# A hybrid encoder block on one core: gathered expert rows for a quarter of the tokens, and overlapped stage hand-overs

### What does this kernel compute?

```python
merged = (gates[:, :, 0] * (o_hg @ w_up_hg) + gates[:, :, 1] * (o_dil @ w_up_dil)
          + gates[:, :, 2] * (o_mem @ w_up_mem))
x = x + merged @ w_out
...
# peer_ffn: expert_idx and gate are (512, 8, 16), from top-16 of top-16 + top-16 scores
u_sel = expert_u[idx]
a = jnp.einsum('tkd,td->tk', u_sel, xs)
hid = jax.nn.gelu(a, approximate=False) * g
return jnp.einsum('tk,tkd->td', hid, expert_v[idx])
```

### Which lines change?

For the last 128 tokens (one of four tiles) the second expert product is no longer part of the dense one. Each of the 128 tokens sits on a partition; for each of its 128 chosen experts e an indirect DMA from GpSimd gathers the 8 KB value row of every token (1 MB in all), another indirect DMA has gathered the 128 GELU values (4 bytes each), and VectorE adds row times hidden value into four PSUM banks. The rows must lie contiguous in DRAM, so SyncE copies `w_v` (134 MB) from DRAM to DRAM in 256 pieces of 512 KB between the weight loads of the mixer stages; the written runs are 512 bytes. The dense product covers 384 tokens, over four PSUM banks instead of two, and the gate matrix is built for 384 tokens (96 rounds of one-hot products instead of 128). VectorE's loop over the sub-blocks is written out instead of looped. Ahead of the last sub-block the sum is copied, turned by 16 transposes and added to `y`.

Apart from that, at each stage's start the first two chunks are interleaved by halves, so each input tile that arrives serves the first half of both chunks before the second half's tiles are waited for; the last recurrence head and the last merge tile are written out, and the splitting of the next stage's input is placed inside them.

```diff
-U_1, U_2, U_3, U_B, U_C = 24, 8, 8, 64, 24
+U_1, U_2, U_3, U_B, U_C = 24, 8, 8, 48, 40
 TB = 32
-NTB = T // TB
+TD = T - P
+NTB = TD // TB
+NE = NK * NK
+HID_BLOCK = 32
+ROW_BUFS = 3
+ROW_LAG = 3
...
+def gathers_at():
+    at = {}
+    for e in range(P):
+        at.setdefault(1 + e if e < HID_BLOCK else 33 + (3 * (e - HID_BLOCK)) // 2, []).append(("act", e))
+    for e in range(P):
+        at.setdefault(36 + (3 * e) // 2, []).append(("row", e))
+    return at
...
# SyncE
+            row_pieces = v_rows.rearrange("(jb jl i) (kt d) -> jb kt i jl d", jl=HT, i=P, d=P)
+            def stream_and_move(w, first, pieces):
+                for n in range(w.shape[0]):
+                    s = n % 4
+                    sp.wait_ge(w_lo_made, first + n - 3)
+                    sp.dma_start(raw[s][:], w[n]).then_inc(w_loaded[s], 16)
+                    if n < len(pieces):
+                        q = pieces[n]
+                        if q >= 4:
+                            sp.wait_ge(v_moved[q % 4], 16 * (q // 4))
+                        sp.dma_start(row_pieces[q // KT, q % KT], w_v[q]).then_inc(v_moved[q % 4], 16)
...
# GpSimd
+            def gather_act(e):
...
+                nc.gpsimd.indirect_dma_start(act_sparse[:, e:e + 1], None, act_values,
+                                             bass.IndirectOffsetOnAxis(act_index[:, e:e + 1], 0))\
+                    .then_inc(act_in[e // HID_BLOCK], 16)
+            def gather_row(e):
...
+                if e >= ROW_BUFS:
+                    pool.wait_ge(rows_added, e - ROW_BUFS + 1)
+                nc.gpsimd.indirect_dma_start(rows[:, e % ROW_BUFS], None, v_rows,
+                                             bass.IndirectOffsetOnAxis(v_index[:, e:e + 1], 0))\
+                    .then_inc(rows_in[e % ROW_BUFS], 16)
+            for q in range(2 * NK):
+                m = 2 * C_V + 4 + q
+                if m < HALVES:
+                    pool.wait_ge(w_hi_made, m + 1)
+                    nc.gpsimd.tensor_tensor(wlo[m % 4][:], raw[m % 4][:], whi[m % 4][:], ALU.subtract)\
+                        .then_inc(w_lo_made, 1)
+                for what, e in GATHERS.get(q, []):
+                    (gather_act if what == "act" else gather_row)(e)
...
# VectorE
+            def add_row(e):
+                dve.wait_ge(rows_in[e % ROW_BUFS], 16 * (e // ROW_BUFS) + 16)
...
+                    V.scalar_tensor_tensor(y_sparse, rows[:, e % ROW_BUFS], hid_sparse[:, e:e + 1], y_sparse,
+                                           ALU.mult, ALU.add).then_inc(rows_added, 1)
...
-                    V.tensor_tensor(y[:, x], y[:, x], acc[x % 2][:], ALU.add).then_inc(y_added, 1)
+                    V.tensor_tensor(y[:, x, 0:TD], y[:, x, 0:TD], bank[x % 4][:, 0:TD], ALU.add).then_inc(y_added, 1)
...
+                    for e in rows_added_at(q):
+                        add_row(e)
...
# TensorE
+            def first_pair(n, ready, **operands):
+                for x, u, halves in ((0, 0, 1), (0, 1, 0), (1, 0, 2), (1, 1, 1)):
+                    chunk_half(n + u, 0, 2, x, halves=halves, ready=None if u else ready, **operands)
...
-                    if not (first and x < 2):
-                        pe.wait_ge(y_added, KT * s + (x - 1))
+                    if not (first and x < 4):
+                        pe.wait_ge(y_added, KT * s + (x - 3))
...
-                    half(m, (2 * C_V + x) % 4, acc[x % 2][:], list(range(8)), 8 * par, True, True,
+                    half(m, (2 * C_V + x) % 4, bank[x % 4][:, 0:TD], list(range(8)), 8 * par, True, True, width=TD,
```

More of the change, by code:

```diff
@@ L149, with rows_added_at @@
 PREPARED_AT = [0, 2, 4, 6, 8, 10, 12, 13]
+def gathers_at():
[5 more added lines that the diff above has]
+    return at
+GATHERS = gathers_at()
+def rows_added_at(q):
+    return [e for what, e in GATHERS.get(q - ROW_LAG, []) if what == "row"]
 def key_tiles(g, tt):
@@ L287, in encoder_block_kernel @@
         hg_out = sem("hg_out")
-        mix_in = [sem(f"mix_in{b}") for b in range(3)]
+        mix_in = [sem(f"mix_in{b}") for b in range(2)]
         mix_hi = sem("mix_hi")
@@ L319, in encoder_block_kernel @@
         result_out = sem("result_out")
+        v_moved = [sem(f"v_moved{b}") for b in range(4)]
+        sparse_index = sem("sparse_index")
+        act_in = [sem(f"act_in{b}") for b in range(P // HID_BLOCK)]
+        rows_in = [sem(f"rows_in{b}") for b in range(ROW_BUFS)]
+        rows_added = sem("rows_added")
+        sparse_saved = sem("sparse_saved")
+        sparse_turned = sem("sparse_turned")
         squared = [sem(f"squared{r}") for r in range(4)]
@@ L458, in encoder_block_kernel @@
         y = a(KT, T)
-        gsb = a(2, NTB, 4 * TB)
-        agb = a(4, T)
-        htmp = a(2, T)
+        rows = a(ROW_BUFS, D)
+        htmp = a(2, TD)
+        gsb = early_b[:].rearrange("p a b -> p (a b)").rearrange("p (r b x) -> p r b x", r=2, b=NTB)
+        agb = tab[:, 0:4 * TD].rearrange("p (a b) -> p a b", a=4)
+        saved = rows[:, 0]
+        per_token = [tab[:, 4 * TD + P * k:4 * TD + P * k + P] for k in range(5)]
+        v_index, act_index = (per_token[k].bitcast(U32) for k in range(2))
+        gate_sparse, act_sparse, hid_sparse = per_token[2:5]
         mxs = small[:, 0:8]
@@ L726, in _ @@
                     n = C_H + N_HGC + x // 2
-                    ahead(n, i, N_H, x % 2)
+                    final = last and x == 2 * N_HG_GATES - 1
+                    if not final:
+                        ahead(n, i, N_H, x % 2)
                     if x % 2:
@@ L759, in _ @@
+                        sqrt_table()
+                    if final:
+                        for k in range(2):
+                            mix_high(k)
+                        hd.wait(act, "ms", i)
+                        ha.done(A.activation(hr, hr, ACT.Sqrt), "sqrt")
+                        ahead(n, i, N_H, x % 2)
                     if x % 2:
                         gate_store(n, i, N_H, g % 2, i * N_HG_GATES + (N_MEM_GATES + DIL_S * N_DIL_GATES + g))
-                hd.wait(act, "ms", i)
@@ L762, in _ @@
[L762 to L779, removed]
+                if not last:
+                    hd.wait(act, "ms", i)
+                    ha.done(A.activation(hr, hr, ACT.Sqrt), "sqrt")
+                    hd.wait(act, "o2", i)
+                    act.dma_start(mix_dram[HG + MH + i], hres).then_inc(hg_out, 16)
@@ L780, in _, with mix_high @@
+            def mix_high(k):
+                if k in (0, HT):
+                    act.wait_ge(mix_in[k // HT], 32 if k == 0 else 16)
+                if k == KT - 1:
+                    hd.wait(act, "o2", HG - 1)
+                A.activation(xhi[:, k], mix_tile(k), ACT.Copy).then_inc(mix_hi, 1)
+            with act.Fori(0, HG - 1) as i:
+                hg_head(i)
+            hg_head(HG - 1, True)
+            for k in range(2, KT):
+                mix_high(k)
             for b in range(2):
@@ L959, in sub_block @@
                     if isinstance(s, int) and s == 15:
+                        if x == 0:
+                            act.wait_ge(rows_added, P)
+                            for c in range(4):
+                                A.activation(saved[:, T * c:T * c + T], bank[4 + c], ACT.Copy).then_inc(sparse_saved, 1)
                         if x < KT - 4:
@@ L1201, in _, with hg_head @@
             V.memset(hst, 0.0).then_inc(pads_zero, 1)
-            with dve.Fori(0, HG) as i:
+            def hg_head(i, last=False):
                 hd.done(V.tensor_copy(hpar, lbt[:, i]), "par")
@@ L1300, in _ @@
                 hp.wait(dve, "nm", i)
-                hd.done(V.tensor_scalar(hr, bank[3][:], 1.0 / P, EPS, ALU.mult, ALU.add), "ms")
+                hd.done(V.tensor_scalar(hr, bank[7][:], 1.0 / P, EPS, ALU.mult, ALU.add), "ms")
+                if last:
+                    for k in range(4):
+                        mix_low(k)
                 ha.wait(dve, "sqrt", i)
-                hd.done(V.reciprocal(hr, hr), "rcp")
+                if last:
+                    for p in range(TT):
+                        ins = V.reciprocal(hr[:, P * p:P * p + P], hr[:, P * p:P * p + P])
+                        mix_low(TT + p)
+                    hd.done(ins, "rcp")
+                else:
+                    hd.done(V.reciprocal(hr, hr), "rcp")
@@ L1313, in _ @@
                 dve.wait_ge(mix_hi, k + 1)
-                V.tensor_tensor(xlo[:, k], early(k) if k < HT else late[:, k - HT], xhi[:, k], ALU.subtract)\
-                    .then_inc(mix_lo, 1)
+                V.tensor_tensor(xlo[:, k], mix_tile(k), xhi[:, k], ALU.subtract).then_inc(mix_lo, 1)
+            with dve.Fori(0, HG - 1) as i:
+                hg_head(i)
+            hg_head(HG - 1, True)
+            for k in range(HT, KT):
+                mix_low(k)
             dve.wait_ge(mix_lo, KT)
-            dve.wait_ge(hg_out, 16 * HG + 16)
@@ L1318, in _ @@
             bg_v = prm[:, P_BG:P_BG + N_GATE].rearrange("p (b j) -> p b j", b=3)
[L1319 to L1335, removed]
```

(123 more changed lines are left out.)

116 lines of the change are left out of this document (88 added, 28 removed).

### What did one profiled run look like?

One profiled execution on the slowest core, in us unless ns is written; L12 is line 12 of the kernel. 1 busy time (PEld: TensorE's weight loads), 2 busy tenths in 40 slices (PEclk: granted clock), 3 DMA queues, 4 the chain that ended last, 5 costly groups with the idle time before them and its releaser, 6 DMA issues.

```text
span 4859.2 us, 62646 instructions
## 1 busy us (share of the span) xinstructions
PE 4759.3 (98%) x21848; PEld 3943.2 (81%) x21848; DVE 1997.8 (41%) x3463; ACT 1403.1 (29%) x1808; POOL 2023.4 (42%) x844
## 2 busy tenths in 40 slices
PE   6999999999999999999999999999999999999998
PEld 6878788888878778888888888888788888888886
DVE  6231434443354339920066666610234334343424
ACT  5232333333344332223222222222222222222222
POOL 5323234444434444444444434344444444444442
PEclk9999999999999999999999999999999999999999
DMA  5222233323345332333344444453544444444442
GB/s 189 96 68 84 80 106 103 101 99 106 100 144 169 130 108 91 106 122 122 119 143 164 142 164 149 158 194 122 164 139 146 150 139 147 143 145 148 139 130 87
DMA packets 251748, 626.36 MB, mean 129 GB/s; under 512 B 20128, under 2 KB 86048, under 8 KB 248992
## 3 DMA queue, kind: packets, MB, share of 16 engines
q1 hardware_dynamic: 118656, 432.07, 27.4%
q10 hardware_dynamic: 133024, 193.38, 11.6%
HBM read 533.09 MB, written 92.27 MB: 129 GB/s over the span
## 4 chain that ended last, share of the span: by engine, by line
PE 87%; DVE 1%; DMA 0%; ACT 0%; issue 0%; POOL 0%; ACTq 0%; DVEq 0%; POOLq 0%
PE bank L1526 28%; PE bank L1527 28%; PE bank L1528 28%; PE bank L1837 1%; PE bank L1687 1%; DVE arena L1052 0%; PE bank L1783 0%; DMA arena<-mix_scratch 0%; PE bank L1721 0%; DVE x_lo L1473 0%; DMA arena<-gate_matrix_scratch 0%; PE bank L1733 0%; DVE arena L1467 0%; ACT x_hi L575 0%; PE bank L1737 0%
## 5 line engine op out<-in xcount | busy, mean ns | idle before, releaser
L508 POOL TENSOR_TENSOR w_lo<-w_raw,w_hi 128x1024 fp32r<-128x1024 f32 x824 | 2006.8, 2437 | 2779.0 <-ACT w_hi L532 2779.0
L1526 PE MATMUL bank<-x_hi,w_hi 128*128 128x512 f32 x6464 | 2534.7, 392 | 31.3 <-DVE x_lo L1314 10.5
L1527 PE MATMUL bank<-x_lo,w_hi 128*128 128x512 f32 (+1 forms) x6592 | 2558.8, 388 | 0.0
L1528 PE MATMUL bank<-x_hi,w_lo 128*128 128x512 f32 x6464 | 2519.9, 390 | 0.0
L532 ACT ACTIVATE w_hi<-w_raw 128x1024 fp32r<-128x1024 f32 x824 | 872.0, 1059 | 2011.1 <-PE bank L1528 1972.3
L1526 PEld LDWEIGHTS bank<-x_hi,w_hi 128*128 128x128 f32 x6464 | 1216.8, 188 | 289.5 <-issue 30.1
L1527 PEld LDWEIGHTS bank<-x_lo,w_hi 128*128 128x128 f32 x6592 | 1243.3, 189 | 245.4 <-issue 1.4
L1528 PEld LDWEIGHTS bank<-x_hi,w_lo 128*128 128x128 f32 x6464 | 1215.4, 188 | 255.0
L1494 DVE TENSOR_TENSOR arena<-arena,bank 128x512 f32<-128x512 f32 x256 | 176.0, 688 | 848.3 <-PE bank L1528 848.3
L1441 DVE TENSOR_REDUCE arena<-bank 128x256 f32<-128x512 f32 x256 | 165.2, 688 | 376.4 <-PE bank L1837 376.4
L1467 DVE TENSOR_TENSOR arena<-arena 128x512 f32<-128x512 f32 x128 | 260.3, 2034 | 26.3 <-DMA arena<-gelu_scratch 18.8
(11 more groups left out here) (211 smaller groups left out, 2130.6 us busy)
## 6 DMA issues: line engine op xcount, KB each, us to landing
w_raw<-w_u SPq DMA_DIRECT2D x256, 512.0 KB, 3.5
w_raw<-w_v SPq DMA_DIRECT2D x256, 512.0 KB, 3.5
w_raw<-w_in SPq DMA_DIRECT2D x200, 512.0 KB, 3.5
gate_matrix_scratch<-arena ACTq DMA_DIRECT2D x16, 2048.0 KB, 7.3
arena<-gate_matrix_scratch ACTq DMA_DIRECT2D x32, 1024.0 KB, 7.7
arena<-gelu_scratch ACTq DMA_DIRECT2D x128, 256.0 KB, 3.6
gelu_scratch<-arena ACTq DMA_DIRECT2D x102, 256.0 KB, 2.0
w_raw<-w_up SPq DMA_DIRECT2D x32, 512.0 KB, 3.5
```

What stands on the lines that cost most here:

```text
L508: nc.gpsimd.tensor_tensor(wlo[s][:], raw[s][:], whi[s][:], ALU.subtract).then_inc(w_lo_made, 1)
L1526: M.matmul(out, whi[s][:, k], h, start=f, stop=False)
L1527: M.matmul(out, whi[s][:, k], l, start=False, stop=False)
L1528: ins = M.matmul(out, wlo[s][:, k], h, start=False, stop=e)
```

### What were the times without the change?

| what | value |
|---|---|
| median of the runs | 4862.68 us |
| profiled execution's own time | 4860.99 us |
| its span | 4859.2 us |
| mean granted TensorE clock | 0.992 of full speed |
| busy in the span: TensorE / GpSimd / VectorE / ScalarE | 4759.3 / 2023.4 / 1997.8 / 1403.1 us |
| 3500 to 4000 us (dense second product): TensorE busy, matmuls | 500.00 us, 2208 |
| the same stretch: VectorE / GpSimd busy | 184.22 / 225.64 us |
| the same stretch: DMA share of 16 engines, rate | 0.46, 144 GB/s |
| 500 to 1000 us (mixer projections): DMA share, rate | 0.30, 99 GB/s |
| load of one 1024 KB piece of the gate matrix, in 512-byte runs: issue to landing | 7.7 us |
| load of one 512 KB piece of `w_v`: issue to landing | 3.5 us |

### Did it help?

The edit saved 7.2% of the run time.

The kernel with the change takes 4511.76 us (median of four runs, 4508.90 to 4515.92), the kernel before 4862.35 us (4861.61 to 4864.88): a ratio of 0.9281, interval 0.9269 to 0.9293, 350.6 us less. The forecast was 4540 us, between 4480 and 4635.

What follows compares the result with a forecast made beforehand. The prediction took TensorE, busy for 98% of the span, to bound the kernel. Its terms summed as 4863 - 328 (matmuls) - 15 (one-hot rounds) - 18 (hand-overs) + 35 (DMA) + 3 (transposes, tail) = 4540 us, between 4480 and 4635.

Steps and rivals of the forecast that it cites:

- A 384-column matmul costs 0.173 us: Dense second product: a line through 256 and 512 columns gives 0.173 us; 6144 matmuls save 0.053 us each, about 328 us.
- The dropped one-hot rounds: Gate matrix building: 32 dropped rounds of one-hot matmuls, 4 x 0.12 us each, save 15 us.
- The hand-overs: TensorE's waits at hand-overs: perhaps 18 us saved, of which the wait at the merge's first product is up to 10.5.
- The copy of the value weights: Mixer stage: copying `w_v` in 512-byte runs, about 3 us each, fits beside each half of over 5.4 us, barely.
- VectorE has room: Dense second product: a row's add takes some 2.7 us every 1.5 halves; all VectorE work about 3.5 of 4.16 us per half.
- DMA is tightest: Dense second product: 1.42 MB per half at 324 GB/s takes 4.4 us, above 4.16; over 190 halves some 35 us.
- GpSimd has 1.7 us left per half: Dense second product: 4.16 - 2.44 = 1.7 us per half for up to 1.33 gathers, whose issue no row prices.
- The feared end: Dense second product: at 3.5 us per gather issue, halves take 5.9 us, kernel near 4960 us; chance of slower 0.04.
- The gathers' term: Dense second product: DMA traffic including gathered rows exceeds a half's time over 190 halves, adding some 35 us.
- transposes with the tail: Added transposes and the tail: 3 us more.

### Why was the prediction right?

The main cause of the measured 351 us is the width of the matmuls. The second expert product is 6144 matmuls back to back on an engine that was busy 98% of the span; at 384 columns they start 0.1729 us apart instead of 0.2264. With the product put back to 512 columns, and all else of the change kept, the kernel took 4830.7 us (one run), 319 us more than with the change. The forecast had this term right to 1 us of 329; its price for the gathers rested on the wrong resource.

Point by point:

- **A 384-column matmul costs 0.173 us, from a line through 256 and 512 columns, which saves 328 us.** Right: 0.1729 us measured, 6144 x (0.2264 - 0.1729) = 329 us. The 512-column starts that the prediction read, 2601 to 2603 us, lie in the first expert product and not in the second, but the distance is the same there (2208 matmuls in 500 us). The stage itself fell by 317.7 us, from 1397.6 to 1079.9; 10 of the missing 11 are the gathers.
- **The dropped one-hot rounds save 15 us.** Right: the stage that holds them, with the rest of the first expert product, fell by 17.0 us.
- **The hand-overs save 18 us.** Too much: everything ahead of the first expert product fell by 10.7 us. The wait at the merge went from 10.5 to 5.5 us and that at the output projection from 6.0 to 4.4; interleaving splits these waits (two became six, one became five) but doesn't remove them, probably since the tiles still come at the pace at which they are split.
- **The copy of the value weights fits beside the mixer stage.** Right, and with more room than "barely": the DMA share from 700 to 1300 us went from 0.31 to 0.61, and TensorE was busy for all 600 us in both, with 2851 matmuls in each. A copy took 5.1 us from issue to landing, though, where the prediction reckoned with about 3; half of the gate matrix's 7.7 us for twice the bytes is 3.9.
- **VectorE has room, at about 3.5 us per half.** Right on average: a row's add took 2.35 us where 2.7 were allowed for, and VectorE was busy 145 of 200 us, 3.0 us per half. With all gathers and adds left out the kernel took 4504.9 us, and with the 128 row gathers and their adds, but no value gathers, 4504.6. That VectorE can be late all the same, waiting for GpSimd, was not in the prediction; see the last point.
- **DMA is tightest and costs 35 us.** This is the step that failed. It priced the bytes at 324 GB/s, the rate at full share of the queue that brings the weights, and its sum doesn't give 35 either: 4.4 less 4.16 us over 190 halves is some 42 to 46. With the change the core moved 348 GB/s over 200 us at a share of 0.96, without a wait of TensorE; at that rate the 1.42 MB of a half take 4.08 us, just within its 4.15. With a quarter of each row fetched the share fell to 0.66 and the time did not move (4515.4 us). What the gathers really cost is 7 us of the time (10 us of the stage in the trace), all of it gone when the value gathers alone were left out. The Trainium skill, "DMA: Bandwidth & Descriptors", section "Where 436 GB/s comes from", puts the limit of one core between HBM and SBUF at about 358 GB/s; the trace is near it, at 334 to 348 in windows of 200 us; one window of 40 us (4200 to 4240) moved 365, and there the measurement decides.
- **GpSimd has 1.7 us left per half for up to 1.33 gathers, at a price that no row gave.** Here the room nearly ran out. An issue took 0.99 to 1.05 us, and pauses of 0.16 and 0.30 us go with it. The timeline of GpSimd in the kernel after, over three halves (a group "x2" is two halves with no gather between them):

```profile
3627.13 1.10 POOL L592 DMA_INDIRECT constants<-gelu_scratch,constants  x1 [0.15 <-issue]
3628.53 0.94 POOL L602 DMA_INDIRECT arena<-expert_rows_scratch,constants  x1 [0.30 <-issue]
3629.48 2.41 POOL L610 TENSOR_TENSOR w_lo<-w_raw,w_hi 128x1024 fp32r<-128x1024 f32 x1
3632.05 1.10 POOL L592 DMA_INDIRECT constants<-gelu_scratch,constants  x1 [0.16 <-issue]
3633.46 1.07 POOL L602 DMA_INDIRECT arena<-expert_rows_scratch,constants  x1 [0.31 <-issue]
3634.55 4.76 POOL L610 TENSOR_TENSOR w_lo<-w_raw,w_hi 128x1024 fp32r<-128x1024 f32 x2
3639.47 1.10 POOL L592 DMA_INDIRECT constants<-gelu_scratch,constants  x1 [0.16 <-issue]
```

From 3627.13 to 3639.47 us it does three halves' work in 12.34 us, without a rest; TensorE takes 3 x 24 x 0.1729 = 12.45. That is 99% of the room in these three halves. Over all of 3575 to 4165 us, where both kinds are issued, GpSimd is busy or in such a pause for 95% and waits for `w_hi` most of the rest. The feared end, a slower kernel at 3.5 us per issue, was a factor of three away.

  But GpSimd was not what TensorE waited for. After the start of the product its pauses are five, 7.0 us together, each ahead of one of the 16 sub-blocks, where it needs the last of eight low parts from VectorE (`x_lo`, what is left of gate times GELU after rounding). This is the end of the longest, ahead of 3886.10 us:

```profile
3881.61 2.34 DVE L1652 SCALAR_TENSOR_TENSOR banks<-arena,constants,banks 128x2048 f32<-128x2048 f32 x1
3883.20 2.35 POOL L610 TENSOR_TENSOR w_lo<-w_raw,w_hi 128x1024 fp32r<-128x1024 f32 x1 [0.37 <-ACT w_hi L624]
3884.34 1.64 DVE L1627 TENSOR_TENSOR x_lo<-arena,x_hi 128x384 fp32r<-128x384 f32 x1
```

  TensorE stopped at 3883.39. The `w_lo` of its next half was done by 3880.33, but VectorE was adding a row and began the low part only at 3884.34; and this took 1.64 us instead of 0.55, ending 0.43 us after GpSimd's subtraction. In four of the five pauses the low part so ends 0.42 to 0.43 us after a subtraction. (The profile puts the weight loads' idle time in these pauses down to `w_lo`, 8.6 us, since that landed shortly before; the program waits there for an earlier one.) So a term was missing from the prediction: VectorE has to wait for GpSimd's subtractions to end. That it comes too late because GpSimd is nearly full fits all the runs, but no run varied this alone.

The forecast of 4540 us was 28 us too long. The gathers' term was 25 us too large in the trace (35 against 10), and the hand-overs, 7 us too large, worked the other way. One-hot rounds (17 us, not 15), matmuls (329, not 328) and transposes with the tail (some 2, not 3) came out 4 us better than forecast. The last 6 us are no step of the sum: the profiled execution was the slowest of four, 4 us above the median, and the kernel before stood 2 us lower in its trace than the forecast took it. That the errors partly cancelled is luck.

The 7 us of the gathers are gone when the value gathers are left out, and they arise only where both kinds are issued; leaving out the row gathers alone was not tried. How the value gathers cause them is settled in part. The pauses end with VectorE's low part, held back beside GpSimd's subtraction, and they stay when rows land early. A fill of 0.96 us in place of each value gather cost next to nothing (4505.9 us), and a subtraction of 1.02 us cost more than the gathers do (4521.9 us), so no 4-byte transfer is needed for such pauses. Whether the transfers add to them was not separated.

### What carries over to other kernels?

When one engine is busy for the whole span, price the change first by the distance between two starts at the new shape; a line through two shapes in the trace gave it to 1% here. Then divide each helper's work by the new, shorter period: one that was idle for half of it, like GpSimd here, can be full after the change, and an operation's issue belongs in that sum with its pauses. Helpers that each have room on average can still be late together: ask which of them waits out which. A DMA share near one is no proof of a limit: look whether TensorE loses matmuls in the stretches where it stands there.

### What did the runs show of the hardware?

**An operation between two SBUF operands waits out one of GpSimd's.** VectorE's product of gate and GELU, 384 columns, takes 0.55 us by itself (the mean with no gathers at all), and 2.23 us where it meets the making of `w_lo`. The timeline of the kernel after:

```profile
3875.58 4.75 POOL L610 TENSOR_TENSOR w_lo<-w_raw,w_hi 128x1024 fp32r<-128x1024 f32 x2
...
3878.53 2.23 DVE L1621 TENSOR_TENSOR arena<-constants,early_mix_or_one_hots 128x384 f32<-128x384 f32 x1
...
3880.68 0.54 DVE L1671 TENSOR_TENSOR arena<-arena,banks 128x384 f32<-128x384 f32 x1
```

GpSimd's pair ends at 3880.33, and the product 0.43 us later. The add of a PSUM bank (L1671) keeps its 0.55 us in every run. The Trainium skill, "SBUF — State Buffer", section "SBUF: two separate sides", calls the ports that the two engines share an exclusive lock, which a VectorE operation with two SBUF inputs needs only against a GpSimd operation that reads SBUF. The trace agrees: of VectorE's products and low parts in the dense second product, the 45 that began while GpSimd ran a fill, which reads nothing, took 0.55 us each, and the 32 that began in a subtraction as long averaged 0.99 us. It fits that the subtraction costs more: it follows `w_lo` without a pause, and in that kernel a low part beside two `w_lo` and a subtraction took 6.43 us (at 3748.53 us) and TensorE waited 5.3 us. Beside the issue of a gather the median is 0.55 us, as alone.

**A wait of 2.7 us cost about 1.6 more in clock.** After TensorE's longest wait in the dense product, three matmuls take 0.96 us for a while, 0.32 each, as at the lower of the two clock levels (1.2 GHz; 384 columns are 0.32 us there), and then 0.52 again. The timeline of the kernel after, every third matmul, and the window around it:

```profile
3886.10 0.44 PE L1697 MATMUL banks<-x_hi,w_hi 128*128 128x384 f32 x1 [2.71 <-DVE x_lo L1627]
3886.87 0.53 PE L1697 MATMUL banks<-x_hi,w_hi 128*128 128x384 f32 x1
3887.83 0.53 PE L1697 MATMUL banks<-x_hi,w_hi 128*128 128x384 f32 x1
3888.79 0.53 PE L1697 MATMUL banks<-x_hi,w_hi 128*128 128x384 f32 x1
3889.75 0.44 PE L1697 MATMUL banks<-x_hi,w_hi 128*128 128x384 f32 x1
3890.37 0.33 PE L1697 MATMUL banks<-x_hi,w_hi 128*128 128x384 f32 x1
3890.89 0.33 PE L1697 MATMUL banks<-x_hi,w_hi 128*128 128x384 f32 x1
```

```profile
3880.00:3920.00 40.00, 37.29 (x206) 36.98 (x205) 27.87 (x24) 11.42 (x13) 35.64 (x24) 0.96 0.94 330
```

206 matmuls instead of 231 in 40 us are 25 x 0.173 = 4.3 us, of which 2.7 are the wait. The kernel's shorter waits, of 1.5 us and less, left the granted clock at 1.00 in their windows. With a quarter of each row fetched, two waits of 2.0 us went either way: 1.00 in the 40 us from 3740 us, 0.96 in those from 3940.
